# Two output banks, a new order on VectorE, and one convolution tile on GpSimd, in a two-block network kernel

### What does this kernel compute?

```python
attn = attend_blocked(q_lat, concat([k_ctx, k_lat]), concat([v_ctx, v_lat]))   # 8 heads, softmax
y = merge_branches(u,
        conv_module(z_conv, w_dw, b_dw, ln_g_conv, ln_b_conv, w_pw, b_pw),
        attn @ w_o_mla,
        fourier_mix(z_four, w_fourier, b_fourier), w_bgate, b_bgate, w_out)

def conv_module(zc, w_dw, b_dw, ln_g, ln_b, w_pw, b_pw):
    a, gt = split(zc, 2, axis=-1)
    v = a * sigmoid(gt)                       # 384 channels
    v = depthwise_conv(v, w_dw) + b_dw        # 31 taps over the tokens
    v = layer_norm_2(v, ln_g, ln_b)           # over the 384 channels
    return silu(v) @ w_pw + b_pw
```

### Which lines change?

`TAPS_END`, `ROPES` and `few` place VectorE's taps and rotations anew within `attention2`; in `taps`, `TILES` leaves the third tile of the second layer out, and `convolve` computes that tile on GpSimd, a product and a sum for each tap. The outputs of alternate head pairs go to banks 2 and 3. The convolution's normalisation is placed four units later.

```diff
-TAPS_END = [14, 8]
-MEAN_AT, CENTRE_AT, SQUARE_AT, VARIANCE_AT, DEVIATION_AT, INVERSE_AT, SCALE_AT, SILU_AT, REST_AT = 1, 3, 4, 5, 7, 8, 9, 10, 12
+TAPS_END = [14, 9]
+TAPS_LATE = [0, 0]
+TILES = [3, 2]
+ROPES = [{1: 3, 2: 5, 3: 7}, {0: 3, 1: 5, 2: 7}]
+MEAN_AT, CENTRE_AT, SQUARE_AT, VARIANCE_AT, DEVIATION_AT, INVERSE_AT, SCALE_AT, SILU_AT, REST_AT = 5, 7, 8, 9, 11, 12, 13, 14, 16
 QUERY_LATENTS = [(5, 7, 8), (4, None, None)]
 LN_EPS = 1e-5
 EPS = 1e-6
@@ -461,6 +464,8 @@
         s_gate = sem("gates_ready")
 
         s_conv = sem("convolved")
+        s_product = sem("tap_product_ready")
+        s_summed = sem("tap_added")
         s_centred = sem("conv_centred")
         s_scaled = sem("conv_scaled")
         s_csq = sem("conv_squares_ready")
@@ -585,6 +590,35 @@
                         added.add(ins)
                     else:
                         ins.then_inc(s_hsum, 1)
+
+            def convolve(l):
+
+                m, made, summed = CT - 1, Tally(pool, s_product), Tally(pool, s_summed)
+                w, b = p2("w_dw", l, TAPS * CT), p2("b_dw", l, CT)
+                own = acc[:, m, S:T2]
+
+                def product(k):
+                    wk = w[:, k * CT + m:k * CT + m + 1]
+                    v = vpad[:, m, 1, k:k + S]
+                    if k == 0:
+                        return nc.gpsimd.tensor_scalar(own, v, wk, b[:, m:m + 1], ALU.mult, ALU.add)
+                    return nc.gpsimd.tensor_scalar(acc[:, 1 + k % 2, 0:S], v, wk, None, ALU.mult)
+                for k in range(TAPS):
+                    if k > 2:
+                        summed.n -= 1
+                        summed.wait()
+                        summed.n += 1
+                    made.add(product(k))
+                    if k == 0:
+                        continue
+                    made.wait()
+                    if k > 1:
+                        summed.wait()
+                    ins = nc.gpsimd.tensor_tensor(own, own, acc[:, 1 + k % 2, 0:S], ALU.add)
+                    if k < TAPS - 1:
+                        summed.add(ins)
+                    else:
+                        ins.then_inc(s_conv, 1)
 
             def merge_pairs(l):
 
@@ -649,6 +683,8 @@
                     pool.wait_ge(s_used, U[f"kvk{l}"] + KEYS.index(0) + 1)
                     pool.dma_start(big2[HD:QK, :, :], vt[HD:QK, 3, :].unsqueeze(1).to_broadcast([ROPE, H, T2])
                                    ).then_inc(s_kcopy, 16)
+                    if TILES[l] < CT:
+                        convolve(l)
 
 
         @block.scalar
@@ -1085,7 +1121,8 @@
                         exp(2 * p + 3)
                     if heads.closes(p):
                         head.wait(1)
-                        sc.copy(yhi[:, p // heads.per - 1, c0:T2], banks[2][:, c0:T2]).then_inc(s_ahi, 1)
+                        j = p // heads.per - 1
+                        sc.copy(yhi[:, j, c0:T2], banks[2 + j % 2][:, c0:T2]).then_inc(s_ahi, 1)
                 for k in heads.units_at(heads.pairs):
                     gate4(k)
                     high(u4 + k + AHEAD)
@@ -1858,8 +1895,9 @@
 
                 def taps(self, n):
                     w, b = p2("w_dw", self.l, TAPS * CT), p2("b_dw", self.l, CT)
-                    for _ in range(min(n, TAPS * CT - self.at)):
-                        k, m = self.at // CT, self.at % CT
+                    tiles_ = TILES[self.l]
+                    for _ in range(min(n, TAPS * tiles_ - self.at)):
+                        k, m = self.at // tiles_, self.at % tiles_
                         a = acc[:, m, self.c0:T2].rearrange("p (s t) -> p s t", t=S)
                         v = vpad[:, m, self.c0 // S:2, k:k + S]
                         wk = w[:, k * CT + m:k * CT + m + 1]
@@ -1925,26 +1963,31 @@
                     low(U[f"kvv{l}"] + j + AHEAD)
                 for j in range(FIRST_QUERIES[l], READY_QUERIES[l]):
                     low(query_unit(l, j) + AHEAD)
-                    rope(l, j)
                 for p in range(heads.pairs + 1):
                     for j in heads.queries_at(p - 1):
                         low(query_unit(l, j) + AHEAD)
-                        rope(l, j)
                     for k in heads.units_at(p - 1):
                         branch4(k)
                         low(u4 + k + AHEAD)
                     if p + 1 < heads.pairs:
                         bias(2 * p + 2)
                         bias(2 * p + 3)
-                    if p < TAPS_END[l]:
-                        conv.taps(-(-(TAPS * CT - conv.at) // (TAPS_END[l] - p)))
+                    few = 4 if l == L - 1 else 2
+                    n = 0 if p >= TAPS_END[l] else -(-(TAPS * TILES[l] - TAPS_LATE[l] - conv.at) // (TAPS_END[l] - p))
+                    if p in ROPES[l]:
+                        rope(l, ROPES[l][p])
+                        n = min(n, few)
+                    else:
+                        conv.taps(min(n, few))
+                        n = max(n - few, 0)
                     if p + 1 < heads.pairs:
                         scale(2 * p + 2)
                         scale(2 * p + 3)
                     if heads.closes(p):
                         ahi.wait(1)
                         j = p // heads.per - 1
-                        rest(ylo[:, j, c0:T2], banks[2][:, c0:T2], yhi[:, j, c0:T2])
+                        rest(ylo[:, j, c0:T2], banks[2 + j % 2][:, c0:T2], yhi[:, j, c0:T2])
+                    conv.taps(n)
                 for k in heads.units_at(heads.pairs):
                     branch4(k)
                     low(u4 + k + AHEAD)
@@ -2081,6 +2124,8 @@
                     if j > 2 * DT and j % 2 == 0:
                         sent_low(j // 2 - DT - 1)
                     evac_m2(j)
+                    if j < MEAN_AT:
+                        conv.taps(-(-(TAPS * TILES[l] - conv.at) // (MEAN_AT - j)))
                     conv_norm(l, c0, j)
                 sent_low(DT - 1)
                 if last:
@@ -2447,11 +2492,12 @@
                     pt.wait(2)
                     hh, s, qt = heads.at(2 * p)
                     q0, nk = s * S + qt * P, (s + 1) * S
-                    if heads.closes(p):
+                    if heads.closes(p) and p >= 2 * heads.per:
                         split.wait(1)
+                    own = banks[2 + p // heads.per % 2]
                     for k in range(nk // P):
                         for e in range(2):
-                            ins = te.matmul(banks[2][HD * e:HD * e + HD, q0:q0 + P],
+                            ins = te.matmul(own[HD * e:HD * e + HD, q0:q0 + P],
                                             vt[:, k, (hh + e) * HD:(hh + e + 1) * HD],
                                             pp[:, 2 + e, k * P:(k + 1) * P], start=k == 0, stop=k == nk // P - 1)
                     if heads.closes(p + 1):
@@ -2486,7 +2532,7 @@
                         query(l, j, True)
                     for k in heads.units_at(p):
                         unit4(k)
-                split.wait(1)
+                split.wait(2)
 
             def norm2(c0):
                 by_token(big1[:, 0, :], c0 // P, T2 // P)
@@ -2575,8 +2621,8 @@
                         pe.wait_ge(s_clow, CT * (l + 1))
                     unit(U[f"bm{l}"], j, 0, 0, lambda k: rows(j, 0, k), lambda k: rows(j, 1, k), c0, T2)
                     if j == MEAN_AT:
+                        pe.wait_ge(s_conv, CT * (l + 1))
                         for m in range(CT):
-                            pe.wait_ge(s_conv, CT * l + m + 1)
                             ins = te.matmul(banks[4][:, c0:T2], ones, acc[:, m, c0:T2], start=m == 0, stop=m == CT - 1)
                         ins.then_inc(s_cmean, 1)
                     if j == VARIANCE_AT:
```

### What does the profiler show before the change?

The page is one execution under the profiler, slowest core; times in us unless marked ns, Lnnn a source line. Parts: engine busy times, 40 slices in busy tenths (PEclk is TensorE's granted clock), DMA queues, the critical chain, the costliest instruction groups (busy, mean ns, idle before and its releaser), DMA issues.

```text
span 2865.6 us, 59247 instructions
## 1 busy us (share of the span) xinstructions
PE 2809.7 (98%) x23648; PEld 2738.5 (96%) x23648; DVE 2040.0 (71%) x3307; ACT 1376.7 (48%) x2216; POOL 156.3 (5%) x238
## 2 busy tenths in 40 slices
PE   8999999999999999999999999999999999989998
PEld 8999999999999999999889999999999999879998
DVE  4768785668777777777874476867768667797665
ACT  5665445565546422355544364222642225656544
POOL 0001000001000001010000010100101001000000
PEclk9999999999999999999999999999999999999999
DMA  7446764446656655452212364544645445326554
GB/s 243 162 144 216 236 233 164 157 139 214 224 190 210 212 194 205 164 189 87 82 61 83 112 216 170 206 149 172 219 169 209 144 154 184 105 91 190 171 194 142
DMA packets 148066, 487.75 MB, mean 170 GB/s; under 512 B 16400, under 2 KB 25872, under 8 KB 147728
## 3 DMA queue, kind: packets, MB, share of 16 engines
q1 hardware_dynamic: 126688, 407.22, 42.9%
q0 software_dynamic: 21168, 77.60, 7.9%
HBM read 482.66 MB, written 1.05 MB: 169 GB/s over the span
## 4 chain that ended last, share of the span: by engine, by line
PE 93%; DVE 4%; ACT 1%; issue 1%; DMA 0%; POOL 0%; SPq 0%; DVEq 0%; ACTq 0%; POOLq 0%
PE bank L2198 26%; PE bank L2200 26%; PE bank L2199 26%; PE bank L2116 2%; PE bank L2117 2%; PE bank L2118 2%; DVE wlo L1254 1%; DVE acc L1870 1%; PE aux L2436 1%; PE aux L2543 1%; PE aux L2443 1%; PE bank L2454 1%; PE bank L2220 0%; PE bank L2219 0%; PE bank L2218 0%
## 5 line engine op out<-in xcount | busy, mean ns | idle before, releaser
L2198 PE MATMUL bank<-uhi,whi 128*128 128x256 f32 x4808 | 1350.4, 281 | 0.5 <-DVE wlo L1254 0.5
L2199 PE MATMUL bank<-ulo,whi 128*128 128x256 f32 x4808 | 1337.4, 278 | 0.0
L2200 PE MATMUL bank<-uhi,wlo 128*128 128x256 f32 x4808 | 1337.4, 278 | 0.0
L1254 DVE TENSOR_TENSOR wlo<-raw,whi 128x1024 fp32r<-128x1024 f32 (+3 forms) x850 | 953.2, 1124 | 327.0 <-ACT whi L667 319.9
L667 ACT CAST whi<-raw 128x1024 fp32r<-128x1024 f32 (+3 forms) x850 | 814.0, 963 | 305.6 <-PE bank L2200 202.0
L2198 PEld LDWEIGHTS bank<-uhi,whi 128*128 128x128 f32 x4808 | 904.9, 188 | 11.0 <-issue 7.2
L2199 PEld LDWEIGHTS bank<-ulo,whi 128*128 128x128 f32 x4808 | 906.7, 189 | 3.8 <-issue 3.4
L2200 PEld LDWEIGHTS bank<-uhi,wlo 128*128 128x128 f32 x4808 | 904.8, 188 | 0.0
L2198 PE MATMUL bank<-yhi,whi 128*128 128x256 f32 x1820 | 512.8, 282 | 2.2 <-issue 1.9
L2199 PE MATMUL bank<-ylo,whi 128*128 128x256 f32 x1844 | 513.1, 278 | 0.0
L2200 PE MATMUL bank<-yhi,wlo 128*128 128x256 f32 x1820 | 506.4, 278 | 0.0
(11 more groups left out here) (308 smaller groups left out, 2901.0 us busy)
## 6 DMA issues: line engine op xcount, KB each, us to landing
raw<-in_w_stream SPq DMA_DIRECT2D x674, 512.0 KB, 3.9
big<-in_w_ada POOLq DMA_DIRECT2D x64, 512.0 KB, 3.7
vt<-in_w_ada POOLq DMA_DIRECT2D x51, 512.0 KB, 3.7
raw<-in_w_stream SPq DMA_DIRECT2D x80, 256.0 KB, 2.7
raw<-in_w_stream SPq DMA_DIRECT2D x48, 384.0 KB, 3.1
bbb<-in_w_ada POOLq DMA_DIRECT2D x29, 512.0 KB, 5.1
raw<-in_w_stream SPq DMA_DIRECT2D x32, 192.0 KB, 2.4
raw<-in_w_stream SPq DMA_DIRECT2D x16, 128.0 KB, 2.0
```

Of the source, the lines that this page charges most:

```text
L1254: ve.tensor_tensor(wlo[:, u % SLOTS, 0:n], raw[:, u % SLOTS, 0:n], whi[:, u % SLOTS, 0:n].bitcast(F32), ALU.subtract).then_inc(s_low, 1)
L2198: te.matmul(out_, whi[:, u % SLOTS, w], hi(k)[:, cols], start=k == 0, stop=False)
L2199: te.matmul(out_, whi[:, u % SLOTS, w], lo(k)[:, cols], start=False, stop=False)
L2200: ins = te.matmul(out_, wlo[:, u % SLOTS, w], hi(k)[:, cols], start=False, stop=k == plan.kt[u] - 1)
```

### How fast was the old version?

| | before |
|---|---|
| time, median of 3 runs | 2870.96 us (2864.21 to 2871.52) |
| the profiled execution's own time | 2867.34 us |
| its span | 2865.6 us |
| TensorE busy | 2809.7 us (98%) |
| VectorE busy | 2040.0 us (71%) |
| ScalarE busy | 1376.7 us (48%) |
| GpSimd busy | 156.3 us (5%) |
| TensorE idle in 1390 to 1410 us (first layer's attention) | 20.00 less 16.57 us |
| convolution's first and last tap after the first | start at 1333.9 and 2570.1 us |
| convolution's last column sum on TensorE | starts at 2582.4 us |

### What happened to the run time?

Run time went up by 0.55%.

The changed kernel takes 2880.22 us (median of 17 runs, 2867.18 to 2896.87); the kernel before, on the same chips, 2864.21 us (17 runs, 2856.44 to 2871.52). The ratio is 1.0055, 95% interval [1.0041, 1.0069]: slower by 16 us where 11 to 12 us less was forecast. The profiled execution's span is 2878.6 us; TensorE is busy for 2821.9 us (98%), VectorE 2040.9 us, ScalarE 1376.7 us, GpSimd 219.7 us (before 156.3 us).

What follows compares the result with a forecast made beforehand. TensorE was taken to set the time, with VectorE bounding the second layer's attention. Gains of 9, 1 and 2 us, against up to 1 us lost, made 11 to 12 us less: 2859 us, range 2850 to 2868.

Steps and rivals of the forecast that it cites:

- up to 1 us: Behind the convolution's later normalisation: claimed loss of at most 1 us, set against the gains.
- the tile on GpSimd is off the path: Second layer's attention: GpSimd otherwise free, 61 operations 52 us, with handovers perhaps 60; tile wanted some 90 us later.
- 846 ns: GpSimd's time for a sum of this shape, applied to all 61 products and sums of the second layer's tile.
- The rival that was named: GpSimd operations of some 2.2 us beside busy VectorE: tile 30 us late, about 2885 us; chance of slower 0.05.
- the two gains: Attention in both layers: scaled probability tiles come earlier, and the second output bank removes 4.2 us of waits.
- The first layer's waits for scaled probabilities: First layer's attention: two TensorE waits, 3.4 us of the 9.0, of which 2 us were counted as gained.
- the wait of 4.2 us for the output bank: Second layer's attention: TensorE's three waits until the output bank is read, taken away outright by the second bank.
- 14.8 us of taps: Second layer's attention: 31 taps at 478 ns removed from VectorE, more than TensorE's 10.9 us idle there.
- the 9 us and the 1 us of clock: Second layer's attention: 9 us gained, plus 1 us from TensorE's clock, granted at 0.83 in one stretch.

### Why was the prediction wrong?

The main cause of the measured outcome is the convolution's normalisation, placed four units later. The prediction gave that "up to 1 us", without a working. Moved alone, in the kernel before, it cost 11.8 us by the medians (2879.22 against 2867.44 us; the ratio, 1.0030 [1.0016, 1.0045], makes it 8.6 us); added to the two banks and VectorE's order, 10.9 us (2868.38 against 2857.47 us). The step left out what stands in line ahead of the last operations of the chain. TensorE needs the convolution's low parts for unit 17 of the units behind attention (`bm`). Before, VectorE made them after unit 12; now it makes them after unit 16, while ScalarE's six activations come only after unit 15, with a table load of 1.28 us and a weight's high part between them and VectorE. That order is read from the trace; no run tried the low parts ahead of the weight. TensorE waits 3.5 us in the first layer and 5.2 us in the second, and its clock is at half behind both waits, which costs another 1.8 and 2.4 us in the changed kernel's profile. Nor did the tile need the move: with the normalisation put back, the tile was done at 2539.4 us and the first column sum started at 2575.7 us.

The Trainium skill, "TensorE: Matmul & The Clock Gate", section "What's actually happening", says that a gate halves the clock when TensorE has been little active and gives it back on activity; the trace agrees in that the granted share falls behind these waits, to 0.91 and 0.85 over 20 us.

The second step that failed was that the tile on GpSimd is off the path. That its result is ready in time was right: it was done at 2545.5 us, 44 us before the column sums that read it. But with the normalisation put back, the kernel takes 2864.39 us with the tile on GpSimd and 2857.47 us with it on VectorE; the tile costs 6.9 us there. The stretch of the second layer's attention, 118.5 us in the profile before, shows it directly: 120.7 to 122.3 us in the three profiles with the tile on GpSimd, 112.2 and 112.3 us in the two with the same banks and order and all taps on VectorE. With the tile computed nowhere the ratio to the kernel before is 0.9947 instead of 0.9981, so GpSimd's work alone costs some 10 us. Beside it VectorE's operations with two tensors in SBUF grow on average: a tap from 480 to 579 ns, the low part of a 256-column weight from 423 to 946 ns. A scaling with one tensor in SBUF grew less, from 486 to 544 ns. TensorE waits longer in that stage: 3.2 us instead of 1.1 for one weight, and 6.3 instead of 4.8 us for scaled probabilities. By its granted shares the clock loses 7 us there in the changed kernel (0.90, 0.93, 0.91 and 0.91 of four 20 us). It holds at 1.00 with the banks and the order alone, but not in every kernel without the tile on GpSimd: the kernel before loses 3.4 us there. So the clock's part in this cost is not separated.

The Trainium skill, "SBUF — State Buffer", section "Who interferes with whom", says that a VectorE instruction with two inputs in SBUF contends with a GpSimd instruction that reads SBUF, and that the ports which the two share are an exclusive lock. The trace agrees on the contention: the same operation and shape as a tap, with one input in PSUM, stayed at 484 ns. Had the prediction drawn on this, the 61 operations on GpSimd would not have counted as free. Not every tap was held up: 11 of the 25 beside GpSimd's work took 470 to 480 ns.

The size of a GpSimd operation was off as well: 846 ns were taken from a sum elsewhere in the kernel; sums took 874 ns and the products 1213 ns. The tile took 66 us instead of 60, which by itself was harmless. The rival that was named, a tile that comes too late, did not occur: GpSimd slowed its neighbour rather than being late. (By the prediction's own numbers, 61 operations of 2.2 us against 90 us, that tile would have been 44 us late, not 30.)

Right were the two gains. The first layer's waits for scaled probabilities, 3.4 us, are gone (2 us were counted), and so is the wait of 4.2 us for the output bank. The two banks and VectorE's order alone make the kernel faster, 2857.47 us, ratio 0.9960 [0.9944, 0.9976], and the second layer's attention takes 112.2 instead of 118.5 us. Too large was the worth of taking 14.8 us of taps from VectorE: with the tile computed nowhere that attention takes 109.4 us, 2.7 us less, and the ratio falls only from 0.9960 to 0.9947, about 4 us, where the two intervals overlap. So the 9 us and the 1 us of clock counted for this stage are about what it gave, 9 us, when GpSimd's work was left out; with that work it became 2 to 4 us longer than before.

The sum by the runs: 10.0 us gained, 10.9 us and 6.9 us lost, is 7.8 us slower; measured were 15 to 16 us. Of the rest, 6.9 and 6.3 us stand in the two profiles of the changed kernel as a slower pace of the matmuls near the end, told below, whose cause stays open. Neither of the two costs is clearly larger in these profiles than without the other.

### What carries over to other kernels?

Moving a chain of small operations later is only free if the whole chain still fits ahead of its reader: count the queue of every engine that it passes through, table loads and weight preparation included, and not the last operation alone. Work given to GpSimd was not free for VectorE here while both read SBUF: look at which of VectorE's operations have two SBUF inputs at that time, and whether they are on the path. A wait of TensorE of a few us costs more than itself if the clock falls behind it (here 12.9 us for waits of 8.7), so read the granted clock beside the idle time, and count the clock only where TensorE works.

### What did the hardware show that was not expected?

Matmuls of one shape have two paces at full clock, and keep one for a long time. The windows of TensorE alone (busy us, granted clock, DMA share, GB/s) in a stretch where nothing waits, the kernel before:

```profile
2740.00:2780.00 40.00, 40.00 (x355) 1.00 0.51 163
```

and the changed kernel:

```profile
2740.00:2780.00 40.00, 40.00 (x342) 1.00 0.54 177
```

TensorE is fully busy and at 1.00 in both, with 355 matmuls in one and 342 in the other, 113 against 117 ns each. The listed starts lie evenly, 118 ns apart in the changed kernel and 113 ns before, so the difference is not one of records missing from a trace. From 2700 to 2820 us the changed kernel makes 39 matmuls less, 4.6 us at 117 ns, and the whole stretch between ScalarE's table loads at 2677.2 and 2853.4 us of the kernel before takes 6.9 us more (6.3 us in the second profile). Both profiles of the changed kernel show 342 there; the kernel before and the five other kernels show 355 or 356. But the slow pace isn't the changed kernel's alone: with the later normalisation and all tiles on VectorE, it stands from 1640 to 1800 us, where the first layer's later stages run:

```profile
1680.00:1720.00 40.00, 40.00 (x341) 1.00 0.63 222
```

The kernel before shows 353 matmuls in that window. What sets the pace wasn't tried.
